# The seven score levels of a chunked gated recurrence: products of levels 1 to 5 cut from 64x64 to 32x32

## The chip, the cores and the metric

One NeuronCore of a Trainium2 chip runs the whole kernel. The metric is device time in microseconds of that core, the median of several executions. Everything is float32; the large projections split each operand into a rounded head and a tail and use three products, while the recurrence, which this case is about, multiplies plain float32.

## The reference

The layer works on 1024 latent tokens (and 256 context tokens) of width 1024: adaLN, one input projection, a bidirectional HGRN2 recurrence with 8 heads and a 128x128 state, a pooling mixer, gates, an output projection, a mixture of 16 experts, a final norm. What matters here is the recurrence inside a chunk:

```python
def step(state, inp):
    qc, kc, vc, gc = inp
    b = jnp.cumsum(gc, axis=2)
    rel = jnp.where(causal[:, :, None], b[:, :, :, None, :] - b[:, :, None, :, :], -jnp.inf)
    scores = jnp.einsum('bhtd,bhsd,bhtsd->bhts', qc, kc, jnp.exp(rel))
    o = (jnp.einsum('bhts,bhsv->bhtv', scores, vc)
         + jnp.einsum('bhtd,bhdv->bhtv', qc * jnp.exp(b), state))
```

The score of a query t and a key s carries the product of the forget gates of all positions between them, separately for each of 128 features, once forward and once backward in time.

## The kernel before, in words

The kernel is six phases in a row: `phase_front`, `phase_heads`, `phase_merge`, `phase_project`, `phase_experts`, `phase_final`. Only `phase_heads` is touched. It runs over the 8 heads; the first seven are one hardware loop (`pe.Fori(0, NH - 1)`, L930, and likewise on the other engines), the last stands behind it.

A head has 8 chunks (`NC`) of 128 tokens (`P`). The 128x128 scores of a chunk are built by doubling, in seven levels: at level l, tokens that share the same block of 2^(l+1) and differ in bit l get their score. Keys `k2` and queries `q2` hold two planes (one for each direction in time) which are multiplied after every level by the gate totals of the neighbouring half block. One level is:

- ScalarE, `gather_pairs` (L985): copies the keys of the needed plane into `stage`.
- TensorE, `recur_level` (L842 to L856): for each chunk two products of 64 keys with 64 queries over 128 features, written to `ps_x` at the diagonal 64x64 blocks (levels 0 to 5) or at the two off-diagonal ones (level 6). The keys are the stationary operand, the queries the moving one. Keys 0 to 63 of a chunk give PSUM partitions 0 to 63, keys 64 to 127 partitions 64 to 127, so the two products of a chunk lie on different column groups of the array.
- VectorE, `level` (L1102 to L1123): waits for the products, multiplies keys (L1109), queries (L1111) and totals (L1118), then takes from `ps_x` into `scores`, under the 0/1 mask of this level, just the entries that belong to it (`copy_predicated`, L1122). What `ps_x` holds outside the mask is never read.

Level l of TensorE waits for `pairs{l}` of ScalarE, which follows VectorE's keys of level l-1, and for `p{l-1}`, VectorE's masked copy of level l-1, since `ps_x` has no second buffer.

Between the levels TensorE does, in a fixed order written out in `head` (L896 to L924), the input projection of the next head in 12 tasks (`task`, L782): q0 before level 1, q1 before level 2, then a0, a1, b0, b1 before levels 3 to 6, and so on. A task is 24 products of 512 columns (L86 to L88), its weights split into head and tail by GpSimd. After level 6 come the transposes of the keys, the state updates (L878, read by VectorE's state chain at L1147 and L1154), the outputs (L885 to L887), the transposed values of the next head and the transposed output (L893).

Of the kernel before, what the change touches and what calls it, by code (L numbers as in the profile page):

```python
# [30 lines left out]
P = 128  # L31
D = 1024
T = 1024
# [547 lines left out]
def pair_view(t, level, cols, first):  # L581


    half = 1 << level
    step = (cols if first == 0 else -cols) + half
    return [[2 * half, cols // (2 * half)], [step, 2], [1, half]], first * cols, t


def pair_ap(t, level, first, lo=0, n=T):

    dims, base, tile = pair_view(t, level, T, first)
    dims[0][1] = n // dims[0][0]
    return bass.AP(tile, base + lo, [[2 * T, P]] + dims)


def half_ap(t, c, lo):

    plane = 1 if lo else 0
    return bass.AP(t, plane * T + c * P + lo, [[2 * T, P], [1, P // 2]])


def total_ap(t, level, width, plane0, entry0, entry1):
# [8 lines left out]
def phase_heads(nc, dram, keep, ux_head, ux_tail, first):  # L611
# [13 lines left out]

    TASKS = ["q0", "q1", "a0", "a1", "b0", "b1", "c", "v0", "v1", "vc", "g0", "g1"]
    RING = 5
    HALF = P // 2

    LAST_USE = ["q1", "c", "c", "vc", "g1"]  # L630
    FILL = [name for name in TASKS if name not in ("c", "vc")]
# [6 lines left out]
    with ExitStack() as ctx:  # L638
        def sb(name, shape, dt=F32):
            return ctx.enter_context(nc.sbuf_tensor("h_" + name, shape, dt))  # L640

        def psum(name, shape):
            return ctx.enter_context(nc.psum_tensor("h_ps_" + name, shape, F32))
# [18 lines left out]
        q2 = sb("q2", [P, 2, T])  # L662
        k2 = sb("k2", [P, 2, T])
        stage = sb("stage", [P, T])
# [14 lines left out]
        ps_x = psum("x", [P, NC, P])  # L679
# [85 lines left out]
        def _(pe):  # L765
# [59 lines left out]
            def recur_diagonal(h):  # L825
                pe.wait_ge(v_p.sem, v_p.after(h, "ksum"))
                pe.wait_ge(act_v.sem, act_v.after(h, "v"))
                for c in range(NC):
                    for lo in (0, HALF):
                        last = pe.matmul(ps_x[lo:lo + HALF, c, lo:lo + HALF], k_tok[:, c, lo:lo + HALF],  # L830
                                         q_next[:, c * P + lo:c * P + lo + HALF], start=True, stop=True)
                last.then_inc(pe_r.sem, 1)
# [9 lines left out]
            def recur_level(h, l):  # L842
                if l == 0:
                    pe.wait_ge(act_r.sem, act_r.after(h, "diag"))
                else:
                    pe.wait_ge(act_r.sem, act_r.after(h, f"pairs{l}"))
                    pe.wait_ge(v_r.sem, v_r.after(h, f"p{l - 1}"))
                for c in range(NC):
                    for lo in (0, HALF):
                        if 2 << l <= HALF:  # L850
                            to, queries = lo, pair_ap(q2, l, 0, c * P + lo, HALF)
                        else:
                            to, queries = HALF - lo, half_ap(q2, c, HALF - lo)
                        last = pe.matmul(ps_x[lo:lo + HALF, c, to:to + HALF], stage[:, c * P + lo:c * P + lo + HALF],  # L854
                                         queries, start=True, stop=True)
                last.then_inc(pe_r.sem, 1)  # L856

# [38 lines left out]
            def head(h, g):  # L896

                def t(name):
                    if g is not None:
                        task(g, name)  # L900
                    elif name in FILL:
                        task(NH, name, fill=True)

                recur_diagonal(h)
                recur_context_keys(h)
                recur_level(h, 0)
                recur_start_state(h)
                for l, name in enumerate(("q0", "q1", "a0", "a1", "b0", "b1"), 1):
                    t(name)
                    recur_level(h, l)  # L910
                t("c")
                recur_keys(h, 0)
                t("v0")
                recur_updates(h, 0)
                recur_keys(h, 1)
                t("v1")
                recur_updates(h, 1)
                t("vc")
                recur_output(h)
                if g is not None:  # L920
                    turn_values(g)
                t("g0")
                t("g1")
                recur_turn(h)  # L924
# [1296 lines left out]
def build(nc, dram):  # L2221

    with ExitStack() as ctx:
        def sb(stack, name, shape, dt=F32):
            return stack.enter_context(nc.sbuf_tensor(name, shape, dt))

        keep = {"cols": sb(ctx, "cols", [P, P]), "ident": sb(ctx, "ident", [P, P]),
                "scale2": sb(ctx, "scale2", [P, KT]), "shift2": sb(ctx, "shift2", [P, KT]),
                "csil": sb(ctx, "csil", [P, KT, 2]),
                "lb": sb(ctx, "lb", [P, 2, NH]), "olb": sb(ctx, "olb", [P, 2, NH])}  # L2230
        with ExitStack() as mixer:
            ux_head = sb(mixer, "ux_head", [P, KT, TA], F32R)
            with ExitStack() as plain:
                ux = sb(plain, "ux", [P, KT, TA])
            ux_tail = sb(mixer, "ux_tail", [P, KT, TA], F32R)
            first = {"raw": sb(mixer, "first_raw", [P, 2, KT // 2, P]), "head": sb(mixer, "first_head", [P, 2, KT // 2, P], F32R),
                     "tail": sb(mixer, "first_tail", [P, 2, KT // 2, P], F32R),
                     "landed": [mixer.enter_context(nc.semaphore(f"first_w_landed{i}")) for i in range(2)],
                     "split": Steps(mixer, nc, "first_pool_w", [f"{part}{n}" for n in range(HALVES) for part in ("head", "tail")])}
            phase_front(nc, dram, keep, ux, ux_head, ux_tail, first)  # L2240
            phase_heads(nc, dram, keep, ux_head, ux_tail, first)
        keep["gates"] = sb(ctx, "gate_rows", [P, 2, D])
        probs_t = sb(ctx, "probs_t", [P, T])
        early = {"best": sb(ctx, "early_best", [NE, CAP]), "where": sb(ctx, "early_where", [NE, CAP], U32)}
        with ExitStack() as merge:
            y = sb(merge, "y", [P, KT, T])
            weighed = sb(merge, "weighed", [P, 2, D])
            phase_merge(nc, dram, keep, y, weighed, probs_t)
            phase_project(nc, dram, keep, y, weighed, probs_t, early)
        phase_experts(nc, dram, keep, probs_t, early)  # L2250
        phase_final(nc, dram)
# [30 lines left out]
```

## Time and profile before

| | us |
|---|---|
| runs: median (lowest to highest) | 2046.54 (2046.49 to 2047.37) |
| profiled execution, its own time | 2043.88 |
| its span, first to last instruction | 2042.1 |
| TensorE busy in the span | 1801.0 (88%) |
| VectorE busy | 1306.7 (64%) |
| ScalarE busy | 755.7 (37%) |
| GpSimd busy | 653.9 (32%) |

Mean granted TensorE clock is 0.951 of full speed over the span. The heads run from about 327 to 1060 us of the span. "Busy" of TensorE is the union of its matmul records, whose ends are modelled. A float32 product stands in the trace as two weight loads and two matmul records, a product of the split projection (float32r) as one of each. The profile calls weight loads PEld and tells for each group of instructions what ended the idle time of its engine before it.

### The profile page before, as it was taken

To read this page: it belongs to the slowest core of one execution; us is meant where nothing else is said; L and a number is where in the kernel's file an instruction comes from. 1 tells how busy PE (TensorE), PEld (TensorE's weight loads), DVE (VectorE), ACT (ScalarE), POOL (GpSimd) and SP (SyncE) were. 2 spreads that over 40 slices of the span, in tenths; PEclk is the share of its full clock that TensorE was granted. 3 is DMA by queue.
4 is the path that set the end of the run, shared out by engine and by line. 5 is a ranking of instruction groups with operands and counts; after the bars stand their busy time and mean duration, and the time that the engine had idled before them with its cause. 6 is when DMAs were issued, how large, how long until landed. Compare 5 with 4: busy or idle time off the path is not lost. (4 is left out here: it accounts for less than half of the span.)

```text
span 2042.1 us, 28034 instructions
## 1 busy us (share of the span) xinstructions
PE 1801.0 (88%) x10467; PEld 1492.2 (73%) x10467; DVE 1306.7 (64%) x1416; ACT 755.7 (37%) x915; POOL 653.9 (32%) x389
## 2 busy tenths in 40 slices
PE   4979999999999999999977997971899999999992
PEld 3758777878787878878765875851788788787871
DVE  3770025474646556474626885386799999999984
ACT  3201102132222323132322003533577777777762
POOL 2333343152442424151524430005024243332423
PEclk8989989999999999999998998985899999999996
DMA  7312221010110101010108763324899999999995
GB/s 258 131 65 94 94 65 42 17 46 15 46 43 19 51 26 41 21 46 15 63 37 273 243 225 136 124 85 173 310 363 386 382 388 379 389 374 393 379 324 196
DMA packets 172988, 344.98 MB, mean 169 GB/s; under 512 B 9127, under 2 KB 99980, under 8 KB 172814
## 3 DMA queue, kind: packets, MB, share of 16 engines
q1 hardware_dynamic: 160692, 304.38, 40.9%
q0 software_dynamic: 4608, 16.78, 3.2%
q10 hardware_dynamic: 7642, 23.20, 3.1%
q8 instruction: 30, 0.49, 0.1%
q14 instruction: 16, 0.13, 0.0%
HBM read 308.68 MB, written 35.65 MB: 169 GB/s over the span
## 5 line engine op out<-in xcount | busy, mean ns | idle before, releaser
L2069 DVE TENSOR_TENSOR e_w_tail<-e_w_raw,e_w_head 128x2048 fp32r<-128x2048 f32 x122 | 272.5, 2286 | 8.7 <-ACT e_w_head L1982 8.7
L1982 ACT ACTIVATE e_w_head<-e_w_raw 128x2048 fp32r<-128x2048 f32 x128 | 236.3, 1903 | 16.0 <-DMA e_w_raw<-in_w_e_gate 8.6
L86 PE MATMUL h_ps_z<-ux_head,h_w_head 128*128 128x512 f32 (+1 forms) x560 | 209.6, 374 | 0.0
L88 PE MATMUL h_ps_z<-ux_head,h_w_tail 128*128 128x512 f32 (+1 forms) x560 | 204.8, 366 | 0.0
L87 PE MATMUL h_ps_z<-ux_tail,h_w_head 128*128 128x512 f32 (+1 forms) x560 | 204.8, 366 | 0.0
L1891 POOL TENSOR_TENSOR e_settled<-e_zero_u 128x1 uint32<-128x1 uint32 x16 | 122.6, 7665 | 234.1 <-DVE e_rows L2108 234.1
L86 PE MATMUL h_ps_z<-ux_head,first_head 128*128 128x512 f32 (+1 forms) x352 | 136.6, 388 | 19.4 <-POOL h_w_tail L751 14.5
L2074 DVE TENSOR_TENSOR e_w_tail<-e_w_raw,e_w_head 128x2048 fp32r<-128x2048 f32 x64 | 143.7, 2290 | 8.1 <-ACT e_w_head L1988 8.1
L749 POOL TENSOR_TENSOR h_w_head<-h_w_raw,h_zeros 128x512 fp32r<-128x512 f32 x54 | 58.5, 1083 | 257.4 <-PE h_ps_z L88 254.0
L88 PE MATMUL h_ps_z<-ux_head,first_tail 128*128 128x512 f32 (+1 forms) x352 | 132.5, 376 | 0.0
L87 PE MATMUL h_ps_z<-ux_tail,first_head 128*128 128x512 f32 (+1 forms) x352 | 132.4, 376 | 0.0
L86 PEld LDWEIGHTS h_ps_z<-ux_head,h_w_head 128*128 128x128 f32 x560 | 105.8, 189 | 18.4
L1988 ACT ACTIVATE e_w_head<-e_w_raw 128x2048 fp32r<-128x2048 f32 x64 | 118.6, 1905 | 0.2 <-DMA e_w_raw<-in_w_e_down 0.2
L88 PEld LDWEIGHTS h_ps_z<-ux_head,h_w_tail 128*128 128x128 f32 x560 | 105.7, 189 | 17.3
L985 ACT ACTIVATE h_stage<-h_k 128x1024 f32<-128x1024 f32 x56 | 64.4, 1151 | 144.7 <-DVE h_k L1109 116.0
L87 PEld LDWEIGHTS h_ps_z<-ux_tail,h_w_head 128*128 128x128 f32 x560 | 105.9, 189 | 15.8
L86 PE MATMUL e_ps_down<-e_w_head,e_h_head 128*128 128x512 f32 x256 | 103.4, 404 | 15.5 <-DVE e_w_tail L2074 15.5
L1109 DVE TENSOR_TENSOR h_k<-h_k,h_tot_even 128x1024 f32<-128x1024 f32 x32 | 57.3, 1791 | 84.9 <-PE h_ps_x L854 84.9
L86 PE MATMUL e_ps_gate<-e_w_head,e_x_head 128*128 128x512 f32 x256 | 103.0, 402 | 8.2 <-DVE e_w_tail L2069 4.2
L751 POOL TENSOR_TENSOR h_w_tail<-h_w_raw,h_w_head 128x512 fp32r<-128x512 f32 x54 | 107.6, 1992 | 4.2
L86 PE MATMUL b_ps_z<-ux_head,b_w_head 128*128 128x512 f32 x224 | 91.0, 406 | 15.2 <-DVE b_colpad L545 13.0
L87 PE MATMUL e_ps_gate<-e_w_tail,e_x_head 128*128 128x512 f32 x256 | 101.5, 397 | 0.0
(295 smaller groups left out, 4378.5 us busy)
## 6 DMA issues: line engine op xcount, KB each, us to landing
e_w_raw<-in_w_e_gate SPq DMA_DIRECT2D x64, 1024.0 KB, 9.5
e_w_raw<-in_w_e_up SPq DMA_DIRECT2D x64, 1024.0 KB, 7.1
e_w_raw<-in_w_e_down SPq DMA_DIRECT2D x64, 1024.0 KB, 6.8
m_w_mod<-in_w_mod SPq DMA_DIRECT2D x16, 1024.0 KB, 5.6
h_w_raw<-in_w_in SPq DMA_DIRECT2D x54, 256.0 KB, 2.9
first_raw<-in_w_in SPq DMA_DIRECT2D x36, 256.0 KB, 2.8
wmod<-in_w_mod SPq DMA_DIRECT2D x8, 1024.0 KB, 9.7
m_gate<-scr_gates SPq DMA_DIRECT2D x16, 512.0 KB, 4.5
```

The source lines that it names most:

```text
L86: pe.matmul(out, w[0], x[0], start=start, stop=False)
L87: pe.matmul(out, w[0], x[1], start=False, stop=False)
L88: return pe.matmul(out, w[1], x[0], start=False, stop=stop)
L749: pool.tensor_tensor(w_head[slot], w_raw[slot], zeros[:, 0:1].unsqueeze(2).broadcast_to([P, KT // 2, P]), ALU.add).then_inc(pool_w.sem, 1)
L751: pool.tensor_tensor(w_tail[slot], w_raw[slot], w_head[slot].bitcast(F32), ALU.subtract).then_inc(pool_w.sem, 1)
L985: act.activation(stage[:], pair_ap(k2, l, 0), ACT.Copy).then_inc(act_r.sem, 1)
L1109: v.tensor_tensor(pair_ap(k2, l, 0), pair_ap(k2, l, 0), total_ap(src, l, width, 0, 1, 0), ALU.mult).then_inc(v_r.sem, 1)
L1891: pool.tensor_tensor(settled[:, 1:2], zero_u[:], zero_u[:], ALU.add).then_inc(pool_out, 1)
L1982: act.activation(w_head[:, n % SPLIT], w_raw[:, n % RAW], ACT.Copy).then_inc(act_gu.sem, 1)
L1988: act.activation(w_head[:, (2 * NCH + c) % SPLIT], w_raw[:, (2 * NCH + c) % RAW], ACT.Copy).then_inc(act_d.sem, 1)
L2069: v.tensor_tensor(w_tail[:, n % SPLIT], w_raw[:, n % RAW], w_head[:, n % SPLIT].bitcast(F32), ALU.subtract).then_inc(v_gu.sem, 1)
L2074: v.tensor_tensor(w_tail[:, (2 * NCH + c) % SPLIT], w_raw[:, (2 * NCH + c) % RAW], w_head[:, (2 * NCH + c) % SPLIT].bitcast(F32), ALU.subt ...
```

## The change

Levels 1 to 5 are multiplied in four 32x32 products for each chunk instead of two 64x64 ones, so a level has 32 products in place of 16. For levels 1 to 4 each product is a diagonal 32x32 block (a block of 2^(l+1) tokens fits into 32); for level 5 the keys of one block of 32 meet the queries of the neighbouring block (`to = lo ^ n`). The start partition of the output, 0, 32, 64 or 96, puts the four products of a chunk on four column groups. The diagonal (L830), level 0 and level 6 stay as they are. Nothing changes on the other engines.

```diff
-def half_ap(t, c, lo):
-
-    plane = 1 if lo else 0
-    return bass.AP(t, plane * T + c * P + lo, [[2 * T, P], [1, P // 2]])
+def half_ap(t, level, c, lo, n):
+
+    plane = lo >> level & 1
+    return bass.AP(t, plane * T + c * P + lo, [[2 * T, P], [1, n]])
...
-    HALF = P // 2
+    HALF, QUARTER = P // 2, P // 4
+    SMALL_TILES = range(1, 6)
...
+                n = QUARTER if l in SMALL_TILES else HALF
                 for c in range(NC):
-                    for lo in (0, HALF):
-                        if 2 << l <= HALF:
-                            to, queries = lo, pair_ap(q2, l, 0, c * P + lo, HALF)
+                    for lo in range(0, P, n):
+                        if 2 << l <= n:
+                            to, queries = lo, pair_ap(q2, l, 0, c * P + lo, n)
                         else:
-                            to, queries = HALF - lo, half_ap(q2, c, HALF - lo)
-                        last = pe.matmul(ps_x[lo:lo + HALF, c, to:to + HALF], stage[:, c * P + lo:c * P + lo + HALF],
+                            to = lo ^ n
+                            queries = half_ap(q2, l, c, to, n)
+                        last = pe.matmul(ps_x[lo:lo + n, c, to:to + n], stage[:, c * P + lo:c * P + lo + n],
                                          queries, start=True, stop=True)
```

On TensorE, at level 1 of the head loop, the end of the task q0, the level and the start of the task q1 stood like this before:

```order
L88 MATMUL h_ps_z<-ux_head,first_tail 128x512
L846 REGISTER_ALU
L847 ISA
L854 MATMUL h_ps_x<-h_q,h_stage 64x64 x16
L789 REGISTER_ALU
L86 MATMUL h_ps_z<-ux_head,first_head 128x512
```

and stand like this with the change:

```order
L88 MATMUL h_ps_z<-ux_head,first_tail 128x512
L847 REGISTER_ALU
L848 ISA
L857 MATMUL h_ps_x<-h_q,h_stage 32x32 x32
L790 REGISTER_ALU
L86 MATMUL h_ps_z<-ux_head,first_head 128x512
```

The level keeps its place between the tasks and only its own products change; levels 2 to 5 read the same.

## Rows read from the trace of the kernel before

**Rows 1.** Busy time by stretch; the second is one head, the third its levels 0 to 5.

```profile
core 0: us, PE busy (x) PEld busy (x) DVE busy (x) ACT busy (x) POOL busy (x), PEclk, DMA share, GB/s
410.00:975.00 565.00, 538.76 (x4196) 460.30 (x4195) 325.56 (x429) 152.27 (x312) 204.10 (x129) 1.00 0.11 33
510.70:603.70 93.00, 88.63 (x696) 75.76 (x695) 53.29 (x70) 24.55 (x49) 33.14 (x22) 1.00 0.12 34
```

**Rows 2.** Waits over the whole span: who waited for whom, us, times, longest.

```profile
DVE h_k L1109 <- PE h_ps_x L854: 119.1, 56, 7.9
```

**Rows 3.** Waits of TensorE between 328 and 1040 us.

```profile
PE h_ps_x L854 <- DVE h_scores L1122: 15.0, 16, 1.5
PE h_ps_z L86 <- POOL h_w_tail L751: 11.5, 7, 1.6
PE h_ps_x L854 <- ACT h_scores L996: 3.2, 8, 0.5
```

**Rows 4.** Timeline of TensorE: levels 0 to 4 of one head.

```profile
516.47 1.56 PE L854 MATMUL h_ps_x<-h_q,h_stage 128*64 128x64 f32 x32 [0.38 <-ACT h_scores L996]
...
524.98 1.22 PE L854 MATMUL h_ps_x<-h_q,h_stage 128*64 128x64 f32 x32 [0.39 <-DVE h_scores L1122]
...
531.79 1.15 PE L854 MATMUL h_ps_x<-h_q,h_stage 128*64 128x64 f32 x32
...
540.14 1.15 PE L854 MATMUL h_ps_x<-h_q,h_stage 128*64 128x64 f32 x32 [1.53 <-DVE h_scores L1122]
...
546.89 1.15 PE L854 MATMUL h_ps_x<-h_q,h_stage 128*64 128x64 f32 x32
```

**Rows 5.** Timeline of VectorE: levels 2 and 4 of the same head.

```profile
533.08 2.35 DVE L1109 TENSOR_TENSOR h_k<-h_k,h_tot_even 128x1024 f32<-128x1024 f32 x1 [1.95 <-PE h_ps_x L854]
...
538.77 1.32 DVE L1122 COPY_PREDICATED h_scores<-h_masks,h_ps_x 128x512 f32<-128x512 uint8 x2
...
548.18 1.23 DVE L1109 TENSOR_TENSOR h_k<-h_k,h_tot_even 128x1024 f32<-128x1024 f32 x1 [2.92 <-PE h_ps_x L854]
...
550.59 1.34 DVE L1122 COPY_PREDICATED h_scores<-h_masks,h_ps_x 128x512 f32<-128x512 uint8 x2
```

**Rows 6.** Durations, ns min/median/max, of loads and records: 64, 128 and 2 stationary columns.

```profile
L854 PEld LDWEIGHTS h_ps_x<-h_q,h_stage x1792: 132/138/143, 329.8 to 1025.5; 128*64 128x64 f32 x200
L854 PE MATMUL h_ps_x<-h_q,h_stage x1792: 222/222/291, 329.8 to 1025.5; 128*64 128x64 f32 x200
L878 PEld LDWEIGHTS h_ps_x<-h_v_tok,h_k_tok x256: 187/192/192, 389.4 to 1043.6; 128*128 128x128 f32 x128
L878 PE MATMUL h_ps_x<-h_v_tok,h_k_tok x256: 272/275/275, 389.6 to 1043.7; 128*128 128x128 f32 x128
L340 PE MATMUL ps_row<-wmod,csil x64: 589/592/1061, 41.5 to 60.7; 128*2 128x512 f32 x64
```

**Rows 7.** Timeline of TensorE: 16 records of 128 stationary and 128 moving columns.

```profile
482.56 1.95 PE L878 MATMUL h_ps_x<-h_v_tok,h_k_tok 128*128 128x128 f32 x16
```

**Rows 8.** Timeline of weight loads: the adaLN product L340, on four column groups.

```profile
41.46 0.11 PEld L340 LDWEIGHTS ps_row<-wmod,csil 128*2 128x2 f32 x8 [0.17 <-issue]
41.89 0.10 PEld L340 LDWEIGHTS ps_row<-wmod,csil 128*2 128x2 f32 x4 [0.33 <-issue]
42.32 0.10 PEld L340 LDWEIGHTS ps_row<-wmod,csil 128*2 128x2 f32 x4 [0.32 <-issue]
```

**Rows 9.** DMA queues of the whole span: packets, MB, share of 16 engines.

```profile
q8 instruction: 30, 0.49, 0.1%
```

**Rows 10.** DMA queues between 300 and 410 us, the first pass of the head loop.

```profile
q8 instruction: 6, 0.10, 0.4%
```

**Rows 11.** DMA queues between 410 and 960 us, later passes: the complete list.

```profile
q1 hardware_dynamic: 31680, 15.73, 10.1%
q10 hardware_dynamic: 864, 3.15, 1.6%
q14 instruction: 1, 0.01, 0.0%
```

## The prediction

> **What bounds the kernel now.** The change touches one line of one phase, so I read the busy times by stretch first. Over 565 us of the head loop TensorE is busy 538.76 us, 95% at full clock, VectorE 325.56 us [rows 1]. One head takes 93.0 us, of which TensorE works 88.63 and VectorE 53.29. TensorE is what the phase waits for. But a phase bound by TensorE can still hide a shorter product, so I looked at both ends of a level. The waits show VectorE waiting at L1109 for the products of every one of the 56 levels, 119.1 us in all [rows 2]: VectorE is never late for a level, it starts when the level ends. TensorE in turn waits little, 15.0 us in 16 places for VectorE's masked copy and 3.2 us for ScalarE's first copy [rows 3].
>
> The timeline of one head shows which of the two paths holds where [rows 4]. Level 4 starts 6.75 us after level 3 without a wait: TensorE did its level, then a task, then the next level. Level 3 waited 1.53 us for VectorE, and there VectorE's level 2 took from 533.08 to 540.09 (start of L1109 to end of L1122) where level 4 needed 548.18 to 551.93 [rows 5]. So two kinds of steps: level, task, level on TensorE; or level on TensorE, four operations on VectorE, level. **In both, the duration of the level's own products stands on the path**: the task starts behind them, and so does VectorE. Whatever a level gets shorter, the next level comes earlier, and nothing behind level 6 has a start time of its own: GpSimd works 33.14 us of the 93.0 [rows 1] and TensorE waits for its weights 11.5 us in 7 places [rows 3]. The same holds for the last head, whose levels lie in the same wait row. So the question is only what a level's products cost.
>
> **The cost of a level now.** A level is 16 products, which the trace shows as 32 loads and 32 matmul records, and takes 1.15 us from first start to last end (levels 2 to 4), 1.22 for level 1, 1.56 for level 0 [rows 4]. One record lasts 222 ns [rows 6], so the starts of level 2 are (1.15 - 0.222)/31 = 0.030 us apart. With 128 stationary and 128 moving columns 16 records take 1.95 us [rows 7], a record 275 ns [rows 6]: (1.95 - 0.275)/15 = 0.112 us apart. Half the columns at a quarter of the spacing: the two products of a chunk, on two column groups, run beside each other, and a pair of records takes 0.060.
>
> **The cost of a level after.** 32 products, 64 loads and 64 records of half the columns. If the four products of a chunk run beside each other, there are 16 rounds of four records. From 128 to 64 columns a round fell from 0.112 to 0.060, or 0.052 for 64; 32 fewer take off 0.026 more, which leaves 0.034. Fixed and per-column parts come from the same two rows, and the step is a linear extension of them. The record itself goes from 275 to 222 ns for 64 columns, so to about 195. A level then takes 16 x 0.034 + 0.195 = 0.74 us in place of 1.15, a saving of 0.41 to 0.42.
>
> Does the array take four groups at once, and does the sequencer feed it? One operation in this trace says so: the adaLN product puts its records on four groups [rows 8]. Its weight loads come in bunches of four every 0.43 us, and each bunch of four records has 512 columns to stream. A lone record of that size lasts 592 ns [rows 6], so four of them in 0.43 us is four side by side. The eight loads of the first bunch lie within 0.11 us, of which one load is 0.08 or more, so their starts are some 4 ns apart, with matmuls between them. The new level wants 128 instructions in 16 x 0.034 = 0.54 us, 4.3 ns each. That is as fast as this bunch and much faster than the sustained 64 instructions in 0.93 us now (14.5 ns each), so this is the weak point of the sum. I take 0.74 since the bunch is the nearest row for four groups; the bounds are below.
>
> Level 1 is special. Its queries are read in runs of two elements, and level 0's in runs of one. Level 0 pays (1.56 - 0.25)/31 = 0.042 us for each record of 64 runs, 0.66 ns a run if both groups share one way. A round of the new level 1 is four records of 16 runs, again 64 runs and 0.042 us, above the 0.034. I take 16 x 0.042 + 0.2 = 0.87 in place of 1.22: 0.35 saved. Levels 2 to 5 read runs of four and more, at most 32 runs or 0.021 us a round, and are not held by this.
>
> **The sum.** 8 heads x (4 levels x 0.42 + 0.35) = 16.2 us. Nothing is added on VectorE, ScalarE, GpSimd or a queue: the masked copies read the same tile. The profiled execution, 2043.88, becomes 2027.7; it lay 2.7 us below the median of the runs, 2046.54, so the median becomes **2030.4**. Bounds: no level can save more than if its rounds cost nothing beyond the row's slope (0.026 a round: 0.61, a saving of 0.54, or 22 us in all). A gain of 12 is what is left if feeding costs 0.040 a round.
>
> **Rivals.**
> First, the level is paced by columns read, not by groups. Stationary and moving columns of a level are the same in sum before and after (32 x 64 and 64 x 32). If two groups already take all that the operand reads can give, the rounds cost 0.060 as now and the time stays within 4 us of 2046.5. Speaks for it: level 0, where the form of the read alone made a level 0.4 us longer. Against: the adaLN rows, four moving streams at once, though with two stationary columns only.
>
> Second, and on the other side: **each record costs a start of its own**, whatever its size. Now 32 records start 0.030 us apart; nothing in the trace shows a long run of records closer than that. If that spacing is the sequencer's and not the array's, 64 records take 64 x 0.030 + 0.195 = 2.1 us, 0.95 more than now for each of 40 levels: +38 us, 2085. It decides from the point where a record's spacing stays above 0.015; below it the level is shorter than now. Against it is the bunch at 4 ns. The Trainium skill ("TensorE: Matmul & The Clock Gate", Part 1) states such a rule: matmul starts never lie closer than about 25 ns, however small they are. By it, as an estimate, a level is 64 x 0.025 and 0.2, or 1.8 us, and the kernel about 26 us slower; the bunches of rows 8 disagree with it for records on different groups, and no row here shows it for a long run.
>
> Third, the loop outgrows what stays resident of TensorE's program. Its instructions are fetched in 30 pieces of 0.49/30 MB, 16 KB each [rows 9]. The first pass of the loop fetched 6 [rows 10]; in 550 us of later passes there is not one [rows 11], so the loop stays in. A head is 696 + 695 matmuls and loads [rows 1] in about six pieces; the change adds 320, one to two pieces more. If they no longer fit, each of the 6 jumps back must fetch. A piece that is missed costs between nothing (TensorE's queue still holds work) and, from the 0.4% of 16 engines' time over 110 us that six pieces took, (0.004 x 16 x 110)/6 = 1.2 us of transfer and as much again for its start. With one or two misses for each jump that is 0 to 29 us off the gain (6 x 2 x 2.4); I take 7, half of one miss each, for 2037. The Trainium skill ("Runtime: NRT & Kernel Launch", Instruction fetch mechanics) gives TensorE 2048 instructions in blocks of 256; by it seven or eight blocks of eight would be in use, an estimate that leaves this open.
>
> **How the numbers follow.** Forecast, four groups side by side, 12 to 19 us gained: 0.64. Paced by columns, no change: 0.11. A start for each record, slower: 0.13. Refetching on top of the gain: 0.12, of which a sixth leaves no difference to be seen. A measurement of this kernel tells about 0.2%, 4 us. Faster 0.64 + 0.10 = 0.74, same 0.11 + 0.02 = 0.13, slower 0.13. The range leaves out the slower case and the deeper half of the lower bound: 2027 to 2043.
>
> **What would show it.** The level groups of the changed kernel should read 64 records in about 0.74 us for levels 2 to 5 and 0.87 for level 1, a record 195 ns, a load about 111 (64 columns less took it from 192 to 138 [rows 6], so 32 less take off 27). The period of a head falls from 93.0 to 91.0, TensorE's busy time by some 16 us, VectorE's wait at L1109 from 119 to about 103. Level 0 and 6 stay at 1.56 and 1.15. Levels of 1.15 mean columns pace them; levels clearly above 1.15, up to 2.1, mean a start for each record; right levels with a period above 91 and fetches between 410 and 960 us mean the third rival. A stretch of the heads at the half clock, which no row of before shows there, would break the sum from outside.

## The result, and the profile after

The changed kernel takes 2022.34 us (median of 4 runs, 2021.53 to 2024.04) against 2046.66 before (median of 4 runs): ratio 0.9889, 95% interval 0.9877 to 0.9901, or 20 to 25 us faster. Forecast were 16 us and a range that began at 2027.0. The side was right, the size was not, and the range missed it.

The stretches of [rows 1], in the changed kernel (410 to 940 us, and one head):

```profile
410.00:940.00 530.00, 509.38 (x5046) 433.50 (x5045) 307.34 (x412) 143.37 (x277) 199.08 (x126) 1.00 0.12 36
506.90:597.00 90.10, 86.66 (x855) 73.90 (x854) 52.35 (x70) 24.54 (x49) 33.20 (x22) 1.00 0.12 35
```

A head now holds 1709 loads and matmuls (before 1391, and 320 were added; a few records are missing or lie across an end). It takes 90.1 us where it took 93.0, and TensorE's busy time fell by 1.97. So a head got 2.9 us shorter, 0.9 more than TensorE's work did. The timeline of TensorE, levels 0 to 5 of one head, beside [rows 4]:

```profile
421.63 1.56 PE L857 MATMUL h_ps_x<-h_q,h_stage 128*64 128x64 f32 x32 [0.38 <-ACT h_scores L999]
430.09 0.77 PE L857 MATMUL h_ps_x<-h_q,h_stage 128*32 128x32 f32 x64 [0.35 <-DVE h_scores L1125]
436.44 0.76 PE L857 MATMUL h_ps_x<-h_q,h_stage 128*32 128x32 f32 x64
443.46 0.76 PE L857 MATMUL h_ps_x<-h_q,h_stage 128*32 128x32 f32 x64 [0.61 <-DVE h_scores L1125]
449.80 0.76 PE L857 MATMUL h_ps_x<-h_q,h_stage 128*32 128x32 f32 x64
456.15 0.76 PE L857 MATMUL h_ps_x<-h_q,h_stage 128*32 128x32 f32 x64
```

A level is 64 records in 0.76 us instead of 32 in 1.15, level 1 in 0.77 instead of 1.22. What counts is the distance from level to level: 1 to 2 was 6.81 and is 6.35, 3 to 4 was 6.75 and is 6.34. They give 0.46 and 0.41, as much as the level itself got shorter. But **2 to 3 was 8.35 and is 7.02: 1.33 saved**, and the wait in front of level 3 fell from 1.53 to 0.61. That step hangs on VectorE's level 2, beside [rows 5]:

```profile
437.33 1.38 DVE L1112 TENSOR_TENSOR h_k<-h_k,h_tot_even 128x1024 f32<-128x1024 f32 x1 [1.53 <-PE h_ps_x L857]
438.64 2.32 DVE L1114 TENSOR_TENSOR h_q<-h_q,h_tot_even 128x1024 f32<-128x1024 f32 x1
440.88 1.26 DVE L1121 TENSOR_TENSOR h_tot_odd<-h_tot_even 128x256 f32<-128x256 f32 x1
442.06 1.34 DVE L1125 COPY_PREDICATED h_scores<-h_masks,h_ps_x 128x512 f32<-128x512 uint8 x2
```

It lasts 6.07 us from first start to last end, where it lasted 7.01, with the same operations on the same data. The other engine at work is GpSimd, which splits two pieces of weights into head and tail as soon as the task q1, in front of level 2, has freed their slots. Its timeline, changed kernel:

```profile
436.59 1.04 POOL L750 TENSOR_TENSOR first_head<-first_raw,h_zeros 128x512 fp32r<-128x512 f32 x1 [6.67 <-PE h_ps_z L88]
437.71 2.17 POOL L752 TENSOR_TENSOR first_tail<-first_raw,first_head 128x512 fp32r<-128x512 f32 x1
439.83 2.03 POOL L750 TENSOR_TENSOR first_head<-first_raw,h_zeros 128x512 fp32r<-128x512 f32 x1
441.94 1.35 POOL L752 TENSOR_TENSOR first_tail<-first_raw,first_head 128x512 fp32r<-128x512 f32 x1
```

and before:

```profile
531.95 1.04 POOL L749 TENSOR_TENSOR first_head<-first_raw,h_zeros 128x512 fp32r<-128x512 f32 x1 [7.12 <-PE h_ps_z L88]
533.06 1.28 POOL L751 TENSOR_TENSOR first_tail<-first_raw,first_head 128x512 fp32r<-128x512 f32 x1
534.30 2.03 POOL L749 TENSOR_TENSOR first_head<-first_raw,h_zeros 128x512 fp32r<-128x512 f32 x1
536.41 2.15 POOL L751 TENSOR_TENSOR first_tail<-first_raw,first_head 128x512 fp32r<-128x512 f32 x1
```

Read the pairs side by side. Before, GpSimd's first tail began 0.02 us ahead of VectorE's keys (533.06 and 533.08): GpSimd took 1.28 and VectorE 2.35. Now VectorE begins 0.38 ahead (437.33 and 437.71): VectorE takes 1.38 and GpSimd 2.17. Both engines stretch each other, and the shorter level shifted who meets whom.

The trace of before already held this comparison. In its last head VectorE began 0.07 us ahead of GpSimd instead of 0.02 behind, and the same two operations took:

```profile
998.28 1.23 DVE L1109 TENSOR_TENSOR h_k<-h_k,h_tot_even 128x1024 f32<-128x1024 f32 x1 [2.54 <-PE h_ps_x L854]
998.35 2.31 POOL L751 TENSOR_TENSOR first_tail<-first_raw,first_head 128x512 fp32r<-128x512 f32 x1
```

My theory after this: five levels save 0.4 each, and level 2 besides moves VectorE against GpSimd by 0.4 us, which is worth 0.94 more in each head of the loop. The rivals: all levels save alike, or VectorE's stretch has another cause.

### The profile page after: what moved, and what is told of

The parts are those of the page before. It is cut to its first block and busy times, and to the rows that moved or that the text cites. A ratio compares the mean times of both kernels' runs of the same rounds, so it can differ in the third digit from the quotient of the medians.

```text
span 2021.2 us, 30594 instructions
## 1 busy us (share of the span) xinstructions
PE 1786.1 (88%) x11747; PEld 1479.3 (73%) x11747; DVE 1301.3 (64%) x1416; ACT 755.4 (37%) x915; POOL 653.7 (32%) x389
## 5 line engine op out<-in xcount | busy, mean ns | idle before, releaser
L86 PE MATMUL b_ps_z<-ux_head,b_w_head 128*128 128x512 f32 x224 | 92.3, 412 | 16.2 <-DVE b_colpad L545 13.0
L1112 DVE TENSOR_TENSOR h_k<-h_k,h_tot_even 128x1024 f32<-128x1024 f32 x32 | 50.8, 1588 | 78.9 <-PE h_ps_x L857 78.9
```

Of the source, the lines that this page charges most:

```text
L86: pe.matmul(out, w[0], x[0], start=start, stop=False)
L1112: v.tensor_tensor(pair_ap(k2, l, 0), pair_ap(k2, l, 0), total_ap(src, l, width, 0, 1, 0), ALU.mult).then_inc(v_r.sem, 1)
```

## The experiments

Executions of one kernel scatter by several us here, so the "period" is the finer measure: the mean distance of the last seven diagonals, which are six heads, in the profiled execution. It is 93.04 before and 90.09 with the change. Each ratio is taken against executions of the kernel before from the same set of runs.

| kernel | median us | ratio to before, 95% | period us |
|---|---|---|---|
| the change | 2022.34 | 0.9889 (0.9877 to 0.9901) | 90.09 |
| level2_only | 2035.33 | 0.9961 (0.9948 to 0.9974) | 91.71 |
| all_but_level2 | 2033.44 | 0.9947 (0.9934 to 0.9960) | 91.42 |
| hold_before | 2033.80 | 0.9950 (0.9937 to 0.9963) | 91.42 |
| hold_after | 2019.64 | 0.9873 (0.9859 to 0.9888) | 89.43 |
| level0_too | 2021.73 | 0.9886 (0.9871 to 0.9901) | 90.10 |
| diagonal_too | 2026.77 | 0.9913 (0.9892 to 0.9934) | 91.03 |
| diag_levels_hold | 2019.55 | 0.9877 (0.9858 to 0.9897) | 89.80 |
| one_group_after_another | 2086.51 (one run) | | 98.16 |
| levels0to4 | 2024.22 | 0.9894 (0.9878 to 0.9911) | 90.48 |
| levels0to4_hold | 2015.96 | 0.9855 (0.9839 to 0.9872) | 89.83 |
| diagonal_added | 2026.69 | 0.9902 (0.9886 to 0.9919) | 90.88 |

### One level against four

```diff
-    SMALL_TILES = range(1, 6)
+    SMALL_TILES = (2,)
```

> Only level 2 is cut to 32x32. Theory (a level saves its 0.39 us, and level 2 besides moves VectorE's level 2 against GpSimd's two weight splits behind the task q1, which saves another 0.94 us in each of the 7 loop heads): 8 x 0.39 + 7 x 0.94 = 9.7 us faster than before, head period 93.04 -> 91.7. Rival (all five levels save alike, and what is over comes from elsewhere): 24/5 = 4.8 us faster, period 92.4. My recorded sum taken alone: 3.4 us.

and the complement, `SMALL_TILES = (1, 3, 4, 5)`:

> Levels 1, 3, 4 and 5 at 32x32, level 2 at 64x64. Theory: the distance from the end of the task q1 to VectorE's level 2 is as before, so four levels save 0.39 each and nothing more: 8 x 4 x 0.39 = 12.5 us faster, period 91.5, VectorE's L1112 of level 2 again at 2.35 us and TensorE's wait at level 3 again at 1.5. Rival (all levels alike): 4 x 4.8 = 19 us faster, period 90.7.

Level 2 alone shortens the period by 1.33 us, the four others together by 1.62, 0.405 each. The two add up to the change's 2.95. A level is a level except level 2, which is worth three of them. Over whole executions the first came out 8.0 us faster (5.3 to 10.6), the second 10.8 (8.2 to 13.5), a little less than 8 periods say; if all levels saved alike, it would have been 4.8 and 19.

With level 2 large again, VectorE's keys of level 2 and TensorE's wait in front of level 3 are back at the size of before (all_but_level2):

```profile
530.50 2.35 DVE L1112 TENSOR_TENSOR h_k<-h_k,h_tot_even 128x1024 f32<-128x1024 f32 x1 [1.96 <-PE h_ps_x L857]
537.56 0.76 PE L857 MATMUL h_ps_x<-h_q,h_stage 128*32 128x32 f32 x64 [1.53 <-DVE h_scores L1125]
```

### Taking GpSimd away from VectorE's level 2

```diff
                 for n in range(HALVES):
+                    if n == RING:
+                        pool.wait_ge(v_r.sem, v_r.after(h, "t2"))
                     split(g, n)
```

> The kernel before, but GpSimd splits the two weight pieces whose slots q1 frees only once VectorE has its totals of level 2. Theory (the stretch of VectorE's level 2 from 4.1 to 7.0 us is GpSimd's doing): those operations return to 1.23, 1.22 and 0.3, TensorE's wait of 1.53 at level 3 goes, the splits fall beside level 3 where VectorE has slack; 8 x 1.5 = 12 us faster, period 91.5. Rival (VectorE's stretch has another cause, such as the form of the level 2 operands): no gain, or slower if b0 then waits for its weights.

> The same hold in the changed kernel. Theory: there only 0.6 us of wait is left at level 3, so 8 x 0.6 = 5 us faster than the changed kernel, 27 to 29 us faster than before, period 89.5; and against the held kernel before just the five levels' own saving, 8 x 5 x 0.39 = 15.6 us, is left. Rival (the extra gain does not hang on GpSimd): the difference between the two held kernels stays at 22 to 24 us.

The kernel before with the hold, VectorE's timeline at level 2:

```profile
531.38 1.23 DVE L1111 TENSOR_TENSOR h_k<-h_k,h_tot_even 128x1024 f32<-128x1024 f32 x1 [1.94 <-PE h_ps_x L856]
532.53 1.22 DVE L1113 TENSOR_TENSOR h_q<-h_q,h_tot_even 128x1024 f32<-128x1024 f32 x1
533.66 0.42 DVE L1120 TENSOR_TENSOR h_tot_odd<-h_tot_even 128x256 f32<-128x256 f32 x1
534.00 1.35 DVE L1124 COPY_PREDICATED h_scores<-h_masks,h_ps_x 128x512 f32<-128x512 uint8 x2
```

and GpSimd's, whose first split comes only behind the totals:

```profile
534.32 1.04 POOL L749 TENSOR_TENSOR first_head<-first_raw,h_zeros 128x512 fp32r<-128x512 f32 x1 [11.20 <-DVE h_tot_odd L1120]
```

Alone, the three operations take 1.23, 1.22 and 0.42 us instead of 2.35, 2.06 and 1.51, so the stretch is GpSimd's doing and not the operands'. With these durations the rows of the result read as turns: an operation that starts while the other engine has one under way ends about its own duration after that one's end. Before, GpSimd's tail ended at 534.34 and the keys at 535.43, 1.09 later (alone they take 1.23); with the change the keys ended at 438.71 and the tail at 439.88, 1.17 later (unhindered it takes 1.28). This is a reading of the rows; what arbitrates between the two engines no run shows.

TensorE's level 3 follows level 2 by 6.74 us without a wait. Period 91.42, and between the two held kernels lie 1.99 us, five times 0.40. **Without GpSimd in the way at level 2 the change is worth its levels by the periods, 8 x 1.99 = 16 us (the medians of the two kernels lie 14.2 apart); the other 0.95 a head it owes to the shifted encounter.** The last head does not take part, since VectorE was ahead of GpSimd there before the change: TensorE waited just 0.44 us for VectorE before level 3, and waits 0.67 now.

### Are four groups really side by side?

```diff
-                for c in range(NC):
-                    for lo in range(0, P, n):
+                for lo, c in [(lo, c) for lo in range(0, P, n) for c in range(NC)]:
+                    if True:
```

> The changed kernel with its products ordered so that eight in a row go to the same column group (lo outside, chunk inside). If the gain comes from records on different groups running beside each other, neighbours now queue: a round of 0.034 for each record, 64 x 0.034 + 0.2 = 2.4 us for a level, 1.6 us x 40 = 66 us slower than the changed kernel, about 2089. If TensorE looked ahead and took records of other groups from further back, or if records were cheap for their size alone, a level would stay at 0.76.

Level 2 in the timeline of TensorE:

```profile
544.64 1.91 PE L857 MATMUL h_ps_x<-h_q,h_stage 128*32 128x32 f32 x64
```

The same 64 records in another order take 1.91 us: (1.91 - 0.196)/63 = 27 ns from start to start, against (0.76 - 0.196)/63 = 9 ns when neighbours go to different groups. No record of another group was taken from further back to fill the time. (The loop is shared, so levels 0 and 6 were reordered too; level 0 went from 1.56 to 2.59, level 6 from 1.15 to 1.90.) I expected 2.4 us: the mechanism held, the cost of a lone record is 0.027 and not 0.034. That the total, 2086.5, came near the expected 2089 is in part luck: levels 1 to 5 account for 40 x 1.15 = 46 us of the 64, and 14 come from levels 0 and 6, which the expectation left out.

### Level 0 and the diagonal

```diff
-    SMALL_TILES = range(1, 6)
+    SMALL_TILES = range(0, 6)
```

> Levels 0 to 5 at 32x32. Level 0 reads its queries element by element, 1.56 us at 64x64. If the reads of all column groups share one way, as my sum for level 1 had it, level 0 stays at about 1.5 us and nothing is gained; if each group reads for itself, its four records of 32 run beside each other in half the time of a pair of 64: 16 x 0.042 + 0.22 = 0.9 us, and since VectorE waits for level 0 too, the period falls from 90.1 by 0.65 to 89.5, 5 us faster than the changed kernel.

> The diagonal at 32x32 as well as levels 0 to 5. Its products fall from 1.15 to 0.76 us. But ScalarE is still in its copy L985 when they end, and takes the scores only behind it, so the saving is not on the path: period within 0.1 us of level0_too. If it were on the path, 0.39 less.

> Diagonal and levels 0 to 5 at 32x32, and GpSimd held until VectorE's totals of level 2: both gains together. Period 89.4 (held, changed) less 0.65 for level 0 if that is gained, 88.8; 4.3 us x 8 = 34 us faster than before, and 10 faster than the changed kernel. If reads are shared: 89.4, 29 us faster than before.

Level 0 fell from 1.56 to 0.89 us, so each group reads its queries for itself. That refutes the reading limit in my sum. But the period stayed at 90.10 where 89.5 was expected, rose to 91.03 with the diagonal where no change was expected, and the kernel with all and the hold (89.80, expected 88.8) is no better than the hold alone. In level0_too the step from level 0 to level 1 did get shorter, from 8.5 us to 7.8 in the mean of six heads, so the gain was there and was lost elsewhere. The timeline of level0_too at the diagonal shows where:

```profile
508.54 1.15 PE L831 MATMUL h_ps_x<-h_q_next,h_k_tok 128*64 128x64 f32 x32 [1.02 <-issue]
```

TensorE waits for nothing but its own instructions. DMA queues of level0_too between 420 and 940 us, where before and with the change (as in [rows 11]) the queue q8 does not appear:

```profile
q8 instruction: 51, 0.84, 0.6%
```

and its waits of TensorE between 410 and 940 us:

```profile
PE h_ps_x L831 <- issue: 6.2, 6, 1.2
```

The loop no longer stays resident: 51 fetches in 5.8 passes. To tell the number of instructions from what level 0 does with them, two kernels: one with as many instructions as the change (level 0 small, level 5 large again, `range(0, 5)`), without and with the hold, and one with 64 more and level 0 untouched (the change, with the diagonal at 32x32).

> Levels 0 to 4 at 32x32 and level 5 back at 64x64: as many instructions in the head loop as the changed kernel, 64 fewer than level0_too. Theory (level0_too lost part of its gain to fetching TensorE's program again in every pass of the loop, which 64 more instructions set off): no instruction fetch between 420 and 940 us, no TensorE wait on issue at the diagonal, level 0 at 0.89 us, period 90.1 - 0.67 + 0.40 = 89.85. Rival (the fetches came from level 0's form or from the higher rate of instructions, not from their number): fetches stay, period 90.3 or more.

> The same with GpSimd held until the totals of level 2. Theory: both gains and no refetch, period 89.42 - 0.27 = 89.15, 31 us faster than before and a few us faster than the changed kernel; the best of the kernels tried by its period. Rival as for levels0to4: 89.5 or more.

> The changed kernel with the diagonal at 32x32 as well, level 0 as it is: 64 more instructions than the changed kernel, in a place that is not on the path by my reading (ScalarE's copy L985 ends later). Theory of the number: 8 or 9 fetches in each pass of the loop come back, TensorE waits on issue at the diagonal for 0.8 to 1.4 us in each pass, the period rises above 90.1, by up to 1 us. Rival (fetches depend on what level 0 does): none between 420 and 940 us and a period of 90.1.

levels0to4 and levels0to4_hold have no fetch between 420 and 940 us and no wait on issue at the diagonal. diagonal_added has 52 fetches in 5.7 passes, and of TensorE's waits between 410 and 940 us this one:

```profile
PE h_ps_x L831 <- issue: 7.0, 6, 1.4
```

So **the number decides: the change leaves room for fewer than 64 instructions more**, and 64 more, in level 0 or in the diagonal, bring about nine fetches of the program in every pass. 1.2 us of issue wait a pass at the diagonal goes with a period 0.8 above the change's, for products that are shorter. How much of the 0.8 is the fetches alone stays open: in four of its eight heads VectorE's keys of level 0 also took 3.0 to 3.2 us, for the reason that follows, and the step from level 0 to level 1 accounts for 0.36 of the 0.8.

The sizes I expected of levels0to4 and levels0to4_hold failed, though: 90.48 instead of 89.85, and 89.83 instead of 89.15. The timeline of VectorE at level 0 in levels0to4:

```profile
515.96 3.11 DVE L1112 TENSOR_TENSOR h_k<-h_k,h_tot_even 128x1024 f32<-128x1024 f32 x1 [1.24 <-PE h_ps_x L857]
```

and GpSimd's in the same microseconds:

```profile
515.93 1.03 POOL L750 TENSOR_TENSOR h_w_head<-h_w_raw,h_zeros 128x512 fp32r<-128x512 f32 x1
517.04 6.32 POOL L752 TENSOR_TENSOR h_w_tail<-h_w_raw,h_w_head 128x512 fp32r<-128x512 f32 x1
```

In the change, the same two operations of the same head stand like this:

```profile
512.55 1.03 POOL L750 TENSOR_TENSOR h_w_head<-h_w_raw,h_zeros 128x512 fp32r<-128x512 f32 x1
513.24 2.44 DVE L1112 TENSOR_TENSOR h_k<-h_k,h_tot_even 128x1024 f32<-128x1024 f32 x1 [1.88 <-PE h_ps_x L857]
```

With level 0 ending 0.7 us earlier, VectorE starts beside the beginning of GpSimd's split, and its keys take 3.11 us instead of 2.44. They end 2.11 us after the end of that split (519.07 and 516.96), in the change 2.10 us after it (515.68 and 513.58): GpSimd's split sets when they end, not TensorE's level. So level 0 is followed by level 1 at 8.53 us in this head, in both kernels. The 0.67 us are given back whole: the same mechanism as at level 2, with the other sign. No run holds GpSimd back at level 0, so this part rests on the rows. In level0_too the keys did not run into it (2.2 to 2.5 us in the heads of the loop), because the wait for the fetches had delayed TensorE by about as much: there the gain is lost to the fetches, here to GpSimd. By whole executions levels0to4_hold is the fastest kernel tried, by period hold_after is; the intervals of the two overlap, and which is the better stays open. Both beat the change by their periods.

## Why the prediction was wrong

- **A level's own cost: right within 0.1 us.** 0.74 predicted for levels 2 to 5, 0.76 measured; a record 195 ns predicted, 196 measured, a load 111 and 112. The rounds come at (0.76 - 0.196)/16 = 0.035 us, where 0.034 was taken. For level 1 I took 0.87 for a shared read of short runs; measured 0.77, and level0_too shows that the groups read beside each other. That term was 0.35 and should have been 0.45, 0.8 us over the kernel.
- **What stands on the path: each level's own duration does, as said.** The hold kernels differ by five times 0.40.
- **The step that failed is "whatever a level gets shorter, the next level comes earlier", with VectorE's part of it taken as a constant.** The row was there, VectorE's level 2 at 7.01 us beside level 4's 3.75 [rows 5], and the sum took it over without asking for its reason; "nothing is added on VectorE, ScalarE, GpSimd" was true and left out that something could be taken away. It is an encounter with GpSimd whose cost depends on a few tenths of a us. That left out 0.94 us in each head of the loop, 6.6 us, and so the period of a head, forecast at 91.0, is 90.1. 16.2 - 0.6 (levels 2 to 5 took 0.02 more each) + 0.8 + 6.6 = 23.0, within the measured 20 to 25.
- **The range** took costs of TensorE alone into its lower bound, and cut that in half. Even the whole bound, 22 us, lies below the 24.3 measured. A bound on what VectorE's level 2 could become (from 7.01 us toward level 4's 3.75, worth up to the 1.53 of wait, 12 us over the kernel) was in the rows and would have held the result.
- **The rivals.** Paced by columns: no, levels fell. A start of 0.030 us for each record: no, 9 ns is the mean spacing. The Trainium skill ("TensorE: Matmul & The Clock Gate", Part 1) states a floor of about 25 ns between matmul starts; the records on different column groups lie 9 ns apart here, and the measurement decides, while the 27 ns of records on one group do not speak against it. Refetching: not in this kernel, which has no instruction fetch in the later passes, but 64 instructions further on.
- Level 0 and 6 stayed at 1.56 and 1.15, VectorE's wait for the levels fell from 119.1 to 103.3 us as said, now in 48 places: at level 1 it often comes too late to wait. No half clock appeared between 410 and 940 us.

In the profiled executions (2043.88 and 2023.07) the gain is 20.8 us, less than 8 periods. The distance from the last diagonal to the last product of L893 shrank by only 0.4 us, though its levels came 1.7 us sooner; there the 48 records of the outputs (L885 to L887, now L888 to L890) took 8.2 us from the first pair's start to the last pair's where they had taken 6.9. More of them ran at the lower clock of 1.2 GHz (the granted clock over these records is 0.64, before 0.76; a pair takes 0.64 us there and 0.39 at full clock), right behind a wait of 2.7 us that is in both kernels.

## What to carry to other kernels

Small products paid here because neighbours in program order go to different column groups: four groups of 32 gave 9 ns a record, the same records group by group 27. When a row shows one operation at twice its usual duration, ask which engine it meets there before calling it a constant: shifting it by 0.4 us was worth more than twice what the shift itself was, and elsewhere took the whole gain back. And count the instructions of a loop before adding more: the instruction queue in the profile shows whether the loop still stays in.

## What was not expected of the hardware

- At level 2 VectorE and GpSimd stretch each other to about twice their time on 128x512 to 128x1024 float32 operands, and of the first pair the one that starts first, even by 0.02 us, keeps its pace or nearly so (1.28 against 2.35, then 1.38 against 2.17). That is no rule for what follows: at level 0 GpSimd's tail, begun 0.4 us behind VectorE's keys, took 6.3 us, while VectorE's queries and totals, begun after it, took 2.27 and 1.21, as long as in the first head of the kernel before, where no split ran beside them (2.26 and 1.22).
- Queries read in runs of one element cost 0.89 us a level at four groups of 32 and 1.56 at two groups of 64: scattered reads are paid by each group beside the others, not one after another.
- A head loop of 1709 recorded loads and matmuls runs without an instruction fetch, one with 64 more fetches about nine pieces of 16 KB in each pass, and not just the piece that does not fit. The Trainium skill ("Runtime: NRT & Kernel Launch", Instruction fetch mechanics) states 2048 instructions in blocks of 256 for TensorE, with the next block fetched while one is executed. By it, as an estimate, 1391 + 320 and some 60 other instructions of a pass are 6.9 blocks and 64 more make 7.2, so seven and eight blocks, and with the next block eight and nine, where eight fit. The trace agrees with a limit in that place.
